# Second modulation of a hybrid mixer and expert layer: from scaled and added weight pieces to column-tiled matmuls

**Trace summary.** How to read it: one execution, slowest core, us unless ns; L and a number is a source line. 1 busy time by engine, 2 the same in 40 slices (tenths; PEclk the granted TensorE clock), 3 DMA queues, 4 the chain that set the end, 5 groups by cost and what they waited for, 6 DMA issues and landing times.

```text
span 1332.6 us, 14914 instructions
## 1 busy us (share of the span) xinstructions
PE 1223.9 (92%) x5608; PEld 522.2 (39%) x5609; DVE 448.5 (34%) x868; ACT 180.2 (14%) x252; POOL 117.8 (9%) x80
## 2 busy tenths in 40 slices
PE   4899999479899999999999999999999999999995
PEld 1246787474433333333333333333333333333331
DVE  2395525974623222232222222222222222222224
ACT  2223333422201000000000000000010000100001
POOL 4002242556000000000000000000000000000000
PEclk9899999769899999999999999999999999999998
DMA  9813117019499949999999999999999699999993
GB/s 334 340 50 114 64 63 286 31 37 387 162 420 431 427 194 407 429 429 427 430 427 429 427 430 428 428 429 428 429 428 392 278 429 428 429 428 430 426 430 154
DMA packets 38727, 452.05 MB, mean 339 GB/s; under 512 B 5336, under 2 KB 7448, under 8 KB 9424
## 3 DMA queue, kind: packets, MB, share of 16 engines
q1 hardware_dynamic: 37328, 447.77, 80.2%
q0 software_dynamic: 1376, 3.98, 1.1%
HBM read 450.68 MB, written 1.05 MB: 339 GB/s over the span
## 4 chain that ended last, share of the span: by engine, by line
PE 60%; DMA 27%; DVE 9%; issue 2%; ACT 1%; SPq 1%; DVEq 0%; ACTq 0%
PE bank L1145 25%; DMA ring<-in_w_gate_up 25%; PE bank L1175 11%; PE bank L772 6%; PE bank L818 3%; PE bank L1102 3%; DMA ring<-in_w_mod 2%; PE bank L1035 2%; PE bank L1158 1%; PE bank L1111 1%; DVE sS L1622 1%; DVE sS L1625 1%; DVE pB L1459 1%; DVE sS L1619 1%; PE bank L1004 1%
## 5 line engine op out<-in xcount | busy, mean ns | idle before, releaser
L1145 PE MATMUL bank<-ring,fB 128*64 128x512 f32 x2176 | 478.2, 593 | 19.4 <-DMA ring<-in_w_gate_up 17.3
L1145 PEld LDWEIGHTS bank<-ring,fB 128*64 128x64 f32 x2176 | 153.6, 137 | 324.0 <-issue 274.9
L1175 PE MATMUL bank<-ring,modrow 128*64 128x512 f32 x1088 | 246.7, 595 | 0.0
L1618 DVE TENSOR_SCALAR fB<-bank 128x512 f32<-128x512 f32 x34 | 23.5, 692 | 416.7 <-PE bank L1145 416.7
L697 ACT ACTIVATE sS<-fB 128x512 f32<-128x512 f32 x34 | 21.5, 631 | 893.3 <-DVE fB L1618 893.3
L1175 PEld LDWEIGHTS bank<-ring,modrow 128*64 128x64 f32 x1088 | 75.0, 136 | 134.0 <-issue 127.3
L451 POOL TENSOR_TENSOR ring<-ring 128x2048 f32<-128x2048 f32 x14 | 64.4, 4603 | 168.9 <-ACT ring L533 168.5
L772 PE MATMUL bank<-hA,ring 128*128 128x512 f32 (+1 forms) x192 | 71.0, 532 | 0.0
L1124 PE MATMUL bank<-modrow,fB 64*128 64x512 f32 x280 | 69.6, 615 | 0.8 <-DVE modrow L1638 0.8
L1102 PE MATMUL bank<-cB,fB 128*64 128x512 f32 x280 | 67.8, 605 | 1.0 <-DVE fB L1589 1.0
L818 PE MATMUL bank<-ring,hA 128*128 128x256 f32 x256 | 59.8, 395 | 0.1
(11 more groups left out here) (310 smaller groups left out, 944.3 us busy)
## 6 DMA issues: line engine op xcount, KB each, us to landing
ring<-in_w_gate_up SPq DMA_DIRECT2D x128, 2048.0 KB, 19.7
ring<-in_w_down SPq DMA_DIRECT2D x64, 2048.0 KB, 17.5
ring<-in_w_mod SPq DMA_DIRECT2D x24, 1024.0 KB, 8.1
ring<-in_w_in SPq DMA_DIRECT2D x12, 1024.0 KB, 23.5
ring<-in_w_out SPq DMA_DIRECT2D x4, 1024.0 KB, 15.7
hA<-in_b_moe POOLq DMA_DIRECT2D x3, 384.0 KB, 9.3
hA<-in_xT SPq DMA_DIRECT2D x1, 1024.0 KB, 6.6
hA<-in_ctxT SPq DMA_DIRECT2D x1, 1024.0 KB, 10.4
```

Source lines behind the costliest of these rows:

```text
L1145: last = mm(b[64 * half:64 * half + 64, :], xg[:, k, :], w[:, col + 512 * half:col + 512 * half + 512], start=(first and k == 0), stop=(k ...
L1175: last = mm(bank[2][64 * half:64 * half + 64, :], actT[:, q, 64 * hh:64 * hh + 64], pair(GPAIR + hh)[:, q * 1024 + 512 * half:q * 1024 + 5 ...
```

**Old kernel.**

- median of 3 runs: 1330.61 us (1329.93 to 1336.43)
- the profiled execution: 1334.38 us, its span 1332.6 us
- TensorE busy: 1223.9 us (92%)
- VectorE busy: 448.5 us (34%)
- ScalarE busy: 180.2 us (14%)
- GpSimd busy: 117.8 us (9%), of which 64.4 us in 14 additions at L451
- chain of waits, by engine: PE 60%, DMA 27%, DVE 9%
- first matmul of the experts (L1145) on the chain: 357.74 us
- TensorE's granted clock, 200 to 260 us, 260 to 300 us, 380 us on: 0.91, 0.63, 1.00
- data moved: 452.05 MB, 420 to 430 GB/s in the expert stage

**Reference program.**

```python
mod = silu(c) @ w_mod + b_mod                  # latent
mod_c = silu(c_ctx) @ w_mod + b_mod            # context
sh1, sc1, g1, sh2, sc2, g2 = split(mod, 6)     # 1024 each
h  = rmsnorm(x,   norm1) * (1 + sc1)  + sh1
hc = rmsnorm(ctx, norm1) * (1 + sc1c) + sh1c
p, pc = h @ w_in, hc @ w_in                    # input projection
y_gla = gla_mixer(p, pc)                       # gated linear attention, 2 directions
y_ssd = ssd_mixer(p, pc)                       # 3x3 convolution, state space scan, 2 directions
x  = x + g1 * (concat(y_gla, y_ssd) @ w_out)
h2 = rmsnorm(x, norm2) * (1 + sc2) + sh2
x  = x + g2 * moe(h2)                          # 32 experts, top 4, clamped SwiGLU
out = rmsnorm(x, final_norm)
```

**Modification.** The 16 pieces of `w_mod` for the second modulation are loaded between the pieces of `w_in` for the feature-major chunks, and TensorE multiplies them there as in the first modulation: the two condition vectors, padded to 32 columns, are the stationary operand, and four 512-column parts of a piece go to four groups of 32 partitions of one bank. VectorE adds the bias. GpSimd issues DMAs that write the eight rows to a DRAM tensor and read them back spread over 128 partitions. The scalings, the additions and the eight broadcast matmuls are gone; the later MISC bank numbers shift by eight.

```diff
+        MOD2_BEFORE = (3, 1, 2, 3, 3, 2)
+        sequence = [("mod1", i) for i in range(N_MOD1)]
+        for a in range(N_IN // 2):
+            done = sum(MOD2_BEFORE[:a])
+            sequence += [("mod2", done + i) for i in range(MOD2_BEFORE[a])] + [("in", a)]
+        sequence += [("mod2", i) for i in range(sum(MOD2_BEFORE), N_MOD2)]
+        sequence += [("in", a) for a in range(N_IN // 2, N_IN)] + [("out", i) for i in range(N_OUT)]
...
@@ gpsimd
+            step(nc.gpsimd.memset(modrow, 0.0))
...
             for r in range(2):
-                acc = front_slot(U_MOD2 + KC * r)
-                for k in range(KC):
-                    u = U_MOD2 + KC * r + k
-                    pool.wait_ge(S["mod2_scaled"], KC * r + k + 1)
...
-                    nc.gpsimd.tensor_tensor(acc, acc, front_slot(u), ALU.add).then_inc(S["mod2_used"], 1)
...
+                pool.wait_ge(S["rows2_ready"], r + 1)
                 for g in range(4):
...
+                    pool.dma_start(mod2_rows[r:r + 1, g, :], modrow[32 * g:32 * g + 1, r, :]).then_inc(S["rows2_out"], 16)
+            pool.wait_ge(S["rows2_out"], 128)
             pool.wait_ge(S["kvmul_ready"], 4)
             pool.wait_ge(S["o_done"], 2)
+            for i, dst in enumerate((g1b, sh2b, w2b, g2b)):
+                src = mod2_rows.rearrange("r g c -> (r g c)")[1024 * i:1024 * (i + 1)]
+                pool.dma_start(dst, src.partition_broadcast(P)).then_inc(S["rows2_in"], 16)
...
@@ scalar
-            def mod2_scale(m):
-                await_unit(sc, U_MOD2 + m)
-                w = front_slot(U_MOD2 + m)
-                A_(w, w, ACT.Copy, scale=cs[:, m % KC, 0:1]).then_inc(S["mod2_scaled"], 1)
...
-            def mod_row(i):
-                sc.wait_ge(S["misc_filled"], M_ROWS[i] + 1)
...
@@ tensor
+            def mod2_units(lo, n):
+                for i in range(lo, lo + n):
+                    r, k = divmod(i, KC)
+                    if k == 0:
+                        pe.wait_ge(*((S["rinv_ready"], 1) if r else (S["row1_ready"], 1)))
+                    mod_unit(U_MOD2[i], bank[r], k, S["mod2_used"])
...
+            mod2_units(0, MOD2_BEFORE[0])
             fm_chunk(0)
             fm_unit(1)
...
-            for a in range(3, len(FM), 2):
-                fm_unit(a)
+            for a in range(1, N_IN // 2):
+                mod2_units(sum(MOD2_BEFORE[:a]), MOD2_BEFORE[a])
+                fm_unit(2 * a + 1)
+            mod2_units(sum(MOD2_BEFORE), N_MOD2 - sum(MOD2_BEFORE))
...
-            for i in range(4):
-                mod_row(i)
             gla_scores(3)
...
-            for i in range(4, 8):
-                mod_row(i)
             pe.wait_ge(S["misc_read"], M_MIXT[1] + 1)
...
@@ vector
+            def rows2(r):
+                v.wait_ge(S["mod2_used"], KC * (r + 1))
+                if r == 0:
+                    v.wait_ge(S["mr"], 64)
+                    TT(modrow[:, 0, :], bank[0], modrow[:, 0, :], ALU.add).then_inc(S["rows2_ready"], 1)
+                else:
+                    step(TT(modrow[:, 1, :], bank[1], modrow[:, 1, :], ALU.add))
+                    step.settle()
+                    TS(modrow[0:64, 1, :], modrow[0:64, 1, :], 1.0, None, ALU.add).then_inc(S["rows2_ready"], 1)
```

More of the change, by code:

```diff
@@ L244, in layer_kernel @@
         job_no = cB[:, 2 * T:2 * T + NJ + 1]
+        mod2_rows = nc.dram_tensor("mod2_rows", (2, 4, 512), F32).ap()
         loaded = [sem(f"slot{i}_loaded") for i in range(FSLOT)]
@@ L254, in layer_kernel @@
         kvarg_ready exp_ready kvmul_ready score_done pt_ready o_done o_copied
-        mod2_scaled mod2_used modsum_ready
+        mod2_used rows2_ready rows2_out rows2_in
         eac_ready xw_ready rb_done arg_ready segexp_ready segm_ready ydiag_done
@@ L281, in layer_kernel @@
         M_ACOL = 4
-        M_ROWS = (11, 12, 13, 14, 29, 30, 31, 32)
-        M_GLA = (5, 7, 9, 15)
-        M_X = 17
+        M_GLA = (5, 7, 9, 11)
+        M_X = 13
         X_ORDER = (2, 3, 0, 1)
[L286 to L289, removed]
+        M_ST = 17
+        M_YOFF = 19
+        M_MIXT = (23, 24, 25, 26)
+        M_H2T = 27
         def in_item_bank(i):
@@ L304, in layer_kernel @@
               ("g", 0, 0), ("g", 1, 0), ("z", 0, 0), ("z", 1, 0)]
-        U_IN = N_MOD1
-        U_MOD2 = U_IN + N_IN
-        U_OUT = U_MOD2 + N_MOD2
-        def consumed(u):
[L311 to L321, removed]
+        MOD2_BEFORE = (3, 1, 2, 3, 3, 2)
[5 more added lines that the diff above has]
+        sequence += [("in", a) for a in range(N_IN // 2, N_IN)] + [("out", i) for i in range(N_OUT)]
+        U_MOD1, U_IN, U_MOD2, U_OUT = ([u for u, (kind, _) in enumerate(sequence) if kind == name]
+                                       for name in ("mod1", "in", "mod2", "out"))
+        def consumed(u):
+            kind, i = sequence[u]
+            if kind == "mod1":
+                return S["mod1_used"], i + 1
+            if kind == "mod2":
+                return S["mod2_used"], i + 1
+            if kind == "out":
+                return S["op_done"], 4 if i < 2 else 8
+            if i < N_IN // 2:
+                return S["fm_done"], 2 * i + 3
+            return S["tm_done"], (3, 5, 6, 7, 8, 9)[i - N_IN // 2]
         def front_slot(u):
@@ L342, in front_unit @@
                 dst = front_slot(u)
[L343 to L348, removed]
+                kind, i = sequence[u]
+                if kind == "mod1":
+                    src = A["w_mod"][i * P:(i + 1) * P, 0:UNIT]
+                elif kind == "in":
+                    src = A["w_in"][i]
+                elif kind == "mod2":
+                    r, k = divmod(i, KC)
                     src = A["w_mod"][k * P:(k + 1) * P, (r + 1) * UNIT:(r + 2) * UNIT]
                 else:
-                    i = u - U_OUT
                     src = A["w_out"][2 * i * P:2 * (i + 1) * P, :].rearrange("(k p) n -> p k n", p=P)
@@ L432, in _ @@
                 pool.dma_start(dst, src).then_inc(S["small_in"], 16)
+            pool.wait_ge(S["consts"], 1)
             for g in range(4):
@@ L442, in _ @@
             for r in range(2):
-                acc = front_slot(U_MOD2 + KC * r)
-                for k in range(KC):
-                    u = U_MOD2 + KC * r + k
-                    pool.wait_ge(S["mod2_scaled"], KC * r + k + 1)
[L447 to L450, removed]
-                    nc.gpsimd.tensor_tensor(acc, acc, front_slot(u), ALU.add).then_inc(S["mod2_used"], 1)
-                pool.wait_ge(S["mod2_used"], (KC - 1) * (r + 1))
-                pool.wait_ge(S["mr"], 64)
+                pool.wait_ge(S["rows2_ready"], r + 1)
                 for g in range(4):
[L455 to L458, removed]
+                    pool.dma_start(mod2_rows[r:r + 1, g, :], modrow[32 * g:32 * g + 1, r, :]).then_inc(S["rows2_out"], 16)
+            pool.wait_ge(S["rows2_out"], 128)
             pool.wait_ge(S["kvmul_ready"], 4)
             pool.wait_ge(S["o_done"], 2)
+            for i, dst in enumerate((g1b, sh2b, w2b, g2b)):
+                src = mod2_rows.rearrange("r g c -> (r g c)")[1024 * i:1024 * (i + 1)]
+                pool.dma_start(dst, src.partition_broadcast(P)).then_inc(S["rows2_in"], 16)
             pool.dma_start(wr, A["w_router"].rearrange("(k p) e -> p k e", p=P)).then_inc(S["late_in"], 16)
@@ L545, in _ @@
                     conv_silu(i - 5)
-                if i in (9, 10, 12):
-                    mod2_scale((9, 10, 12).index(i))
             def tm_evac(i):
@@ L585, in decay_exps @@
                     A_(kx[b], pre[:, n, 1, 0:TX], ACT.Exp, scale=up).then_inc(S["exp_ready"], 1)
-            def mod_row(i):
-                sc.wait_ge(S["misc_filled"], M_ROWS[i] + 1)
-                sc.wait_ge(S["misc_read"], M_ROWS[i])
-                A_(gB[:, 512 * i:512 * (i + 1)], MISC[M_ROWS[i] % 2], ACT.Identity,
-                   bias=1.0 if i in (4, 5) else 0.0).then_inc(S["misc_read"], 1)
             def o_copy(c):
@@ L599, in o_copy @@
                     A_(ov_[:, :, 2 * c + e, :], src, ACT.Copy).then_inc(S["o_copied"], 1)
-            mod2_scale(3)
             tm_evac(1)
@@ L604, in _ @@
             decay_exps(0)
-            mod2_scale(4)
             tm_evac(3)
@@ L608, in _ @@
             decay_exps(1)
-            mod2_scale(5)
             sc.wait_ge(S["misc_read"], M_ACOL + 1)
@@ L616, in _ @@
             decay_exps(3)
-            mod2_scale(6)
-            mod2_scale(7)
             tm_evac(7)
-            mod2_scale(8)
             tm_evac(8)
-            for i in range(4):
-                mod_row(i)
-            mod2_scale(9)
             sc.wait_ge(S["misc_filled"], M_X + 4)
@@ L637, in _ @@
             last.then_inc(S["gla_sq"], 1)
-            mod2_scale(10)
-            mod2_scale(11)
             sc.wait_ge(S["gst"], 1)
@@ L652, in _ @@
                 A_(seg[i % 4], seg[i % 4], ACT.Exp).then_inc(S["segexp_ready"], 1)
-                if i in (1, 3, 5, 7):
-                    mod2_scale(12 + i // 2)
             mix_t(0, 0)
             mix_t(0, 1)
```

(25 more changed lines are left out.)

**Estimate beforehand.** It counted only the front before the experts, a chain of waits alternating between TensorE and VectorE: about +15 us added, about -35 us removed, net -20 to -21 us, giving 1310 us, range 1300 to 1319.

**Outcome.** The kernel now needs 1.2% less time.

The changed kernel takes 1316.22 us (median of 4 runs, 1315.52 to 1318.36) against 1330.95 us for the kernel before (4 runs, 1329.93 to 1336.43): the ratio is 0.9882 with a 95% interval of 0.9866 to 0.9897. Its profiled execution took 1316.51 us, with a span of 1314.7 us.

A forecast was written before the change was run, and what follows sets the result against it.

The forecast's parts named there:

- the end moves with the start of the experts: Expert stage: the end shifts almost one for one with what happens before, later experts being streamed at about 430 GB/s.
- About 15 us more on TensorE among the feature-major chunks: TensorE, 68 to 125 us: 16 added units of 0.86 us take 13.8 us, plus about 1 us waiting for the first three.
- The feared other side: New units spaced 1.94 us each, 31 us, plus 4 us of waits, only 27 us won: 1339 us; slower had chance 0.04.
- 22 us less in the state space stretch: 236 to 279 us: six VectorE operations 22.7 us too long beside GpSimd additions, a 1.9 us ScalarE scaling; 22 us taken.
- The two blocks of row broadcasts: Two blocks of row broadcasts on the chain of waits go, 3.6 us each.
- small waits: About 1 us of small waits was forecast to go, besides the row broadcasts.
- only 2 to 3 us to gain: Around 125 to 146 us: similar operations cost 9 us, but TensorE's own work beneath leaves only 2 to 3 us.
- 33 us, not 35: The forecast's sum of everything removed from the front, given as about -35 us.

**Why the prediction had the direction and the range, and not the size.**

It forecast 1310 us from 1330.6 us, 20.6 us less; measured were 1316.2 us, 14.7 us less, inside the range of 1300 to 1319 us. The interval of the ratio leaves 13.7 to 17.8 us. By the two traces it is 17.9 us, but the profiled execution of the kernel before took 1334.4 us, 3.4 us above its own median. In later groups the kernel before had medians of 1332.4 (11 runs) and 1334.0 us (19 runs); the changed kernel was not run beside them, but with GpSimd fills added it took 1315.6 us beside the former, 16.7 us less. So the gain is more likely in the upper part of the interval, which is an estimate.

The main cause of the outcome is the removal of GpSimd's additions, for what they did to VectorE. In the state space stretch six VectorE operations with two SBUF inputs waited for the end of an addition of 4.5 us: they took 26.3 us together where 3.6 us are usual. The stretch from the first of the state space products on VectorE to the end of the last head's output became 25 us shorter. With six additions of the old length put back into the changed kernel, the whole net gain was gone (1332.8 us, ratio to before 1.0003), though TensorE's row broadcasts and ScalarE's scalings stayed away; with 30 us of GpSimd fills in the same place, which write and don't read, the time stayed at 1315.6 us. And with half of the columns of seven additions left out of the kernel before, without any of the rest of the change, it took 1316.1 us. The Trainium skill, page "SBUF — State Buffer", section "Who interferes with whom", states that a VectorE instruction with two SBUF inputs contends with a GpSimd instruction that reads SBUF and not with one that only writes it. The traces agree: an operation with two SBUF inputs took 0.55 us beside fills, and 3.2 us and 4.1 us beside long additions; a pair with a PSUM input kept its 0.86 us beside additions.

The same stretch in all kernels, by the windows of their traces (67 VectorE operations each):

| kernel | VectorE busy, us | the stretch, us | granted clock |
|---|---|---|---|
| before, additions of 4.5 us | 53.0 | 63.5 | 0.70 |
| before, seven additions halved | 39.5 | 46.6 | 0.79 |
| after, six long additions put in | 45.2 | 52.6 | 0.77 |
| after, twelve short additions put in | 41.1 | 48.7 | 0.79 |
| after, 30 fills put in | 29.5 | 38.4 | 0.91 |
| after | 29.0 | 38.4 | 0.87 |

The stretch is the longer the longer VectorE's operations take, with ScalarE's scalings in it (the first two rows) or without them. The six long additions put back 14 of the 25 us, as they held VectorE up for 16 us and the old ones for 24.

Step by step:

- That the end moves with the start of the experts was right: from the first expert matmul on, both kernels take 975 us.
- About 15 us more on TensorE among the feature-major chunks was right in the sum: the stretch ends 14.6 us later. Its parts were not those of the forecast (0.86 us for each of 16 units, and 1 us of waiting): the three early units cost 0.7 us together, the other 13 cost 12.5 us, and 1.3 us came from a group of 16-row products in between, which ran slower than before (3.8 us against 2.4 with the wait in it). Doing 13 of the 16 units twice cost another 13.3 us, which shows that it is TensorE time and not waiting for pieces. The feared other side, 1.94 us a unit, didn't come: two units take 1.85 us. The Trainium skill, page "TensorEngine Tiling (Array Packing)", section "When to Use Tiling", gives four-fold column tiling for 32 stationary columns; the trace agrees, with four passes of 593 ns started every 0.43 us, the time in which the projection starts one pass of 512 columns (13.9 us for 32).
- 22 us less in the state space stretch was a little low: 25 us. 23 of them lie ahead of the end of the last held operation, where six operations were 22.7 us too long. The other 2 lie behind it, where the same work took 18.7 us at a granted clock of 0.63 before and 16.7 us at 0.74 after. That the clock made these 2 us is not shown: with fills beside it the same work had 0.79 and took 16.8 us.
- The two blocks of row broadcasts, forecast at 3.6 us each, gave 3.1 and 3.6 us. Between the first block and the state space products another 1.6 us went; about 1 us of small waits had been forecast in all.
- The step that failed is "only 2 to 3 us to gain" in the stretch behind the feature-major chunks: 0.2 us came. VectorE was done earlier there, but TensorE's cumulative sums of the decay, which ran in 2.9 us before at a granted clock of 0.95, took 4.1 us at 0.66, and a token-major item of 14 us stood in front of them. Of 1.4 us won ahead of these sums, 1.2 us were lost in them.
- The addition was wrong too. The terms that it names (22, 2 to 3, 7.2 and 1 us) make 33 us, not 35 (the 22 were already meant for the VectorE operations and ScalarE's scaling together). With 33 the forecast would have been 18 us less, which is what the traces show at the first expert matmul. That agreement is in part luck: 25 instead of 22 us made up for 0.2 instead of 2 to 3 us and for what was given back behind the output projection.
- What it didn't see: the loads for the bias split on GpSimd start when the last head is done, and so the split moved by 16.7 us (from 310.1 to 293.4 us) while the output projection moved by 18.9 us. VectorE's first residual addition now meets a GpSimd subtraction and takes 3.8 us instead of 1.7, and the second, at the end of a cast, 1.7 instead of 0.7. 2 us of the gain are lost at that point, of which 1.2 us come back before the experts. With the subtractions of that split cut to 32 columns the changed kernel took 1308.6 us, 7.6 us less: the rest of that sum was a cost in the kernel before as well, where the second norm's two pairs of operations took 3.7 and 3.9 us too.

**What to carry to other kernels.**

Where a VectorE row takes several microseconds in some places and half of one in others, at the same shape, lay GpSimd's timeline beside it: if the long ones end within half a microsecond or so of a GpSimd operation, GpSimd's "free" time is paid for by VectorE. Move such work, make its single instructions short, or let VectorE read one operand from PSUM. Look for it again behind the place that was mended, since work that moves by different amounts meets new partners.

**What the runs showed of the hardware.**

- Twelve GpSimd additions of 128x1024 cost 12.4 us and six of 128x2048 16.6 us, for the same columns read. The held VectorE operations of 128x384 and 128x512 ended 0.4 to 0.6 us behind the end of the one addition that they met, also where the next addition had started 0.1 us behind it: in these traces VectorE got its turn between two GpSimd instructions and not within one.
- Short VectorE operations are held as well: a row of eight (128x128, two SBUF inputs) took 5.5 us beside additions instead of 2.2 us.
- GpSimd's fills of 128x1024 ran at 1.0 us each, 30 in a row, and VectorE operations with two SBUF inputs beside them kept their 0.55 and 0.69 us. Not every VectorE operation is safe beside fills, and two SBUF inputs are not the only case that is held: a TENSOR_SCALAR of 128x8 with a single SBUF input and its result in SBUF took 0.67 us beside fills and 1.74 us beside additions, where 0.17 us are usual, and one of 128x128 on the chain of the kernel before took 4.64 us instead of 0.28 and ended 0.1 us behind an addition:

```profile
136.57 0.25 DVE L1326 TENSOR_SCALAR qv<-gB 128x64 f32<-128x64 f32 x1
136.73 4.64 DVE L1324 TENSOR_SCALAR gB<-gB 128x128 f32<-128x128 f32 x1
```

- TensorE's granted clock goes with such stalls: over the same state space work it was 0.70 with additions of 4.5 us, 0.79 with additions of 2.35 us, and 0.87 without. What the clock adds to the time by itself is not shown: two kernels with 0.87 and 0.91 took the same 38.4 us for that work.
